# Expert blocks of 32 rows in four column groups, taken in pairs, with four projection tiles in the last stage

## The chip, the core and the metric

The kernel runs on one core of one Trainium2 chip. The metric is the device time of one execution in microseconds. TensorE multiplies matrices into PSUM, VectorE (DVE) and ScalarE (ACT) work element by element and copy, GpSimd (POOL) issues the gathers, and SyncE (SP) issues most transfers. All transfers of the core run on 16 DMA engines that its queues share.

## What is computed

A streaming encoder layer for 1024 prompt frames and 32 sample frames of width 1024 (1056 tokens in nine tiles of 128 rows): a convolution and pooling mixer, then a mixture of 32 experts, then a gate with per-layer embeddings. The experts, cut from the reference:

```
g_sel = argmax(g_logits)                        # one of 4 groups
e_val, e_idx = top_k(e_logits of that group, 2) # two of its 8 experts
gate = softmax(e_val) * g_w
hid = silu(xe @ w_gate[e]) * (xe @ w_up[e])     # 1024 -> 512
y   = hid @ w_down[e]                           # 512 -> 1024
h[token] += gate * y                            # for both experts of a token
...
gate = sigmoid(rmsnorm(x) @ w_ple_gate + b_ple_gate)
x = x + gate * (p @ w_ple_proj)                 # p has 256 columns
return rmsnorm(x)
```

Each token goes to two experts, so 2112 rows are shared out over 32 experts. The weights of one expert are 6.3 MB.

## The kernel before

Four stages follow one another, each a block of programs for the five engines, with a barrier between them.

`front` is the mixer; the change does not touch it. `routing` finds on VectorE, in one long chain of small operations (each waits for the one before by `step`), which token stands in which row of which block; TensorE counts and places them with small matmuls (`count_tokens`, `rank_tokens`, `list_tokens`). Beside that chain TensorE computes the projections p @ w_ple_proj for the nine tiles (`turn_p` transposes, `project` multiplies), ScalarE empties them (`leave_p`, `leave_proj`), and SP stores them to `proj_rows`. The first expert's six pieces of weights are copied from `raw_weights` to `weights` here. Pieces 0 to 2 of the second expert can be loaded only when the projections are done, since they take the place of their operands.

`experts` goes through blocks of rows ("items") in the order of the experts. An item is BLOCK rows of one expert, padded. An expert's weights are six pieces of 1.05 MB: GU 0 to 3 (gate and up) and DOWN 0 and 1. SP loads a piece into one of two raw slots; the load waits until the load before it of the same piece has landed and until the copy of the expert two before has freed the slot. ScalarE copies pieces 0, 2 and 4, VectorE 1, 3 and 5, each when TensorE has used the piece for the last time (`w_used`). An item goes on TensorE in this order: `gate_up`, `turn_x` of the next item, `down` of the item before, `turn_hid`. ScalarE makes silu, copies the transposed x and hidden out of PSUM, copies y out of PSUM and stores it; VectorE multiplies silu by up. GpSimd gathers the rows of the next item. With BLOCK = 64 the array is used in two column groups: `SIDES` is 2, an item's product is computed on 64 rows, and the two groups take one half of the output columns each.

```
BLOCK, SIDES = 64, P // 64
for j in range(SIDES):
    last = pe.matmul(ps_gu[side[j], :, :], x_t[:, c, side[of]], w[:, :, share(D_EXP, j)], ...)
for j in range(SIDES):
    act.dma_start(S.y_rows[bass.ds(i * BLOCK, BLOCK), share(D, j)], y[side[j], :])
```

At the end of `experts` SP loads w_ple_gate (four pieces), the first rows of x2 and proj, and three rows of gains, and waits for the gains; VectorE and ScalarE split w_ple_gate in two parts (`ple_hi`, `ple_lo`). `embedding_gate` is the last stage: GpSimd gathers the y rows of each token, VectorE combines them, TensorE transposes (`turn_h`) and multiplies by w_ple_gate (`product`, three matmuls for each), tile by tile.

## Time and profile before

| what | value |
|---|---|
| three runs | 1223.11, 1224.12, 1226.31 us; median 1224.12 |
| the profiled execution | 1224.08 us, span 1222.0 us |
| PE busy | 1091.6 us (89%), 5269 instructions |
| DVE, ACT, POOL busy | 528.0, 489.6, 240.4 us |
| mean granted TensorE clock | 0.944 of full |
| DMA | 303.45 MB, mean 248 GB/s |

The span is the time from the first to the last instruction. The three longer stretches of it are the mixer up to about 456 us, the experts from 508 to 1079 us, and the last stage from 1092.6 us to the end; the routing lies between the first two. Busy time of an engine is not its peak, and the shares are means over stages with different limits.

### The profile page before, as it was taken

What the parts mean: (1) busy time and instruction counts of PE and PEld (TensorE: products, weight loads), DVE (VectorE), ACT (ScalarE), POOL (GpSimd) and SP (SyncE); (2) the same over time, 40 slices, a digit from 0 to 9 for tenths busy, and PEclk for the clock granted to TensorE, in tenths of its full rate; (3) what the DMA queues carried; (4) which work ended last, traced back from release to release, by engine and by line L of the source; (5) the groups of instructions that cost most, each with busy time, mean ns of one, the idle gap of its engine ahead of it and who ended that gap; (6) DMA issues with size and microseconds to landing.
All of it is one profiled execution on the core that took longest, in us unless ns stands there. A gap on an engine that the chain in (4) does not pass through costs nothing. (4 is left out here: it accounts for less than half of the span.)

```text
span 1222.0 us, 17853 instructions
## 1 busy us (share of the span) xinstructions
PE 1091.6 (89%) x5269; PEld 628.7 (51%) x5270; DVE 528.0 (43%) x687; ACT 489.6 (40%) x667; POOL 240.4 (20%) x280
## 2 busy tenths in 40 slices
PE   3799995689769988899999999999999999949997
PEld 2699995567658764333333333333333333317885
DVE  4458895666832217121321321321221221346886
ACT  4433444433421214343542552552552553523333
POOL 1023564243510011011111111111110110112220
PEclk9899997888969988899999999999999999978999
DMA  6031923201202274699899999999999999984651
GB/s 216 25 106 52 256 68 138 75 35 69 87 18 75 104 283 165 254 395 392 313 395 398 363 397 398 360 397 398 364 397 398 360 397 398 396 346 161 237 190 57
DMA packets 150176, 303.45 MB, mean 248 GB/s; under 512 B 12144, under 2 KB 42896, under 8 KB 150139
## 3 DMA queue, kind: packets, MB, share of 16 engines
q1 hardware_dynamic: 135787, 267.83, 59.8%
q0 software_dynamic: 6512, 22.29, 5.2%
q10 hardware_dynamic: 7840, 12.85, 2.8%
q8 instruction: 22, 0.36, 0.1%
q14 instruction: 15, 0.12, 0.0%
HBM read 262.77 MB, written 40.16 MB: 248 GB/s over the span
## 5 line engine op out<-in xcount | busy, mean ns | idle before, releaser
L1742 PE MATMUL ps_gate_up<-weights,x_turned 128*64 128x512 f32 x1568 | 349.5, 598 | 1.4 <-issue 0.7
L105 ACT COPY weights<-raw_weights 128x2048 f32 (+1 forms) x96 | 180.2, 1899 | 104.3 <-issue 47.4
L105 DVE COPY weights<-raw_weights 128x2048 f32 (+1 forms) x96 | 117.9, 1231 | 228.3 <-PE ps_gate_up L1742 96.4
L1742 PEld LDWEIGHTS ps_gate_up<-weights,x_turned 128*64 128x64 f32 x1568 | 109.5, 137 | 206.9 <-issue 205.8
L1755 PE MATMUL ps_y<-weights,h_turned 128*64 128x512 f32 x784 | 180.7, 603 | 2.4 <-ACT h_turned L1658 2.4
L754 DVE SCALAR_TENSOR_TENSOR taps_bank<-a_ext,par,taps_bank 128x640 f32<-128x640 f32 (+1 forms) x152 | 119.7, 787 | 4.0
L1694 DVE TENSOR_TENSOR hidden<-ps_gate_up,act_gate 128x256 f32<-128x256 f32 x49 | 20.8, 424 | 223.0 <-ACT act_gate L1651 223.0
L395 POOL TENSOR_TENSOR conv_pool_taps<-conv_pool_taps,tap_product 128x640 f32<-128x640 f32 (+1 forms) x64 | 91.7, 1433 | 63.4 <-ACT tap_product L485 57.4
L110 POOL COPY token_ids<-item_tokens 128x1 int32 (+1 forms) x49 | 8.9, 183 | 482.9 <-PE ps_x L1729 457.2
L1755 PEld LDWEIGHTS ps_y<-weights,h_turned 128*64 128x64 f32 x784 | 52.6, 137 | 96.0 <-issue 93.4
L485 ACT ACTIVATE tap_product<-a_ext,par 128x640 f32<-128x640 f32 (+1 forms) x80 | 58.1, 744 | 41.5 <-POOL conv_pool_taps L395 27.5
L113 POOL DMA_INDIRECT x_tokens<-h_rows,token_ids x49 | 63.2, 1289 | 38.7 <-POOL token_ids L110 38.7
L62 PE MATMUL bank<-w_out_hi,o_hi 128*128 128x512 f32 (+1 forms) x144 | 59.0, 410 | 4.6 <-DVE o_lo L892 3.6
L62 PE MATMUL ps_gate<-ple_hi,h3t_hi 128*128 128x512 f32 x144 | 58.3, 405 | 0.0
L64 PE MATMUL ps_gate<-ple_hi,h3t_lo 128*128 128x512 f32 x144 | 57.5, 399 | 0.0
L63 PE MATMUL ps_gate<-ple_lo,h3t_hi 128*128 128x512 f32 x144 | 57.2, 397 | 0.0
L64 PE MATMUL bank<-w_out_hi,o_lo 128*128 128x512 f32 (+1 forms) x144 | 57.0, 396 | 0.0
L63 PE MATMUL bank<-w_out_lo,o_hi 128*128 128x512 f32 (+1 forms) x144 | 56.9, 395 | 0.0
L1651 ACT ACTIVATE act_gate<-ps_gate_up 128x256 f32<-128x256 f32 x49 | 18.6, 379 | 81.5 <-PE ps_gate_up L1742 81.5
L1640 ACT ACTIVATE y_tile<-ps_y 128x512 f32<-128x512 f32 x49 | 29.1, 594 | 53.2 <-PE ps_y L1755 53.2
L1658 ACT ACTIVATE h_turned<-ps_h 128x256 f32<-128x256 f32 x49 | 18.8, 384 | 68.4 <-issue 67.9
L1729 PEld LDWEIGHTS ps_x<-ident,x_tokens 128*128 128x128 f32 x196 | 20.9, 142 | 44.7 <-issue 44.7
(273 smaller groups left out, 1567.2 us busy)
## 6 DMA issues: line engine op xcount, KB each, us to landing
raw_weights<-w_exp_gate SPq DMA_DIRECT2D x128, 512.0 KB, 12.3
raw_weights<-w_exp_up SPq DMA_DIRECT2D x128, 512.0 KB, 12.0
raw_weights<-w_exp_down SPq DMA_DIRECT2D x64, 1024.0 KB, 13.0
y_rows<-y_tile ACTq DMA_DIRECT2D x98, 128.0 KB, 5.4
y_rows<-zero_rows SPq DMA_DIRECT2D x16, 512.0 KB, 6.2
x_rows<-x_tile SPq DMA_DIRECT2D x9, 512.0 KB, 2.6
h_rows<-h_tile SPq DMA_DIRECT2D x9, 512.0 KB, 3.0
proj_rows<-projected SPq DMA_DIRECT2D x9, 512.0 KB, 2.7
```

Source lines behind the costliest of these rows:

```text
L62: pe.matmul(out, x_hi, w_hi, start=start, stop=False)
L63: pe.matmul(out, x_hi, w_lo, start=False, stop=False)
L64: return pe.matmul(out, x_lo, w_hi, start=False, stop=stop)
L105: copy(S.work[s][:, :], raw).then_inc(S.w_ready[s], 1)
L113: pool.indirect_dma_start(out=S.x_tokens[:, :], out_offset=None, in_=S.h2_rows.rearrange("t (h n) -> (t h) n", h=SIDES), in_offset=bass.In ...
L395: pool.tensor_tensor(out, out, of(j + 1), ALU.add).then_inc(product_added, 1)
L485: act.activation(product[j % 2][:, 0:cols.stop - cols.start], a_ext[c][:, cols.start + k:cols.stop + k], ACT.Copy, scale=S.par[:, c, k:k + ...
L754: dve.scalar_tensor_tensor(conv[:, c, cols] if last else acc, src, w, acc, ALU.mult, ALU.add)\
L1640: act.activation(y[:, :], ps_y[:, :], ACT.Copy).then_inc(y_left, 1)
L1729: last = pe.transpose(ps_x[:, k, :], x[:, k * P:(k + 1) * P], S.ident[:, :])
L1742: last = pe.matmul(ps_gu[side[j], :, :], x_t[:, c, side[of]], w[:, :, share(D_EXP, j)], start=(k == 0), stop=(k == KD - 1))
L1755: last = pe.matmul(ps_y[side[j], :], h_t[:, c, side[of]], w[:, share(D, j)], start=(k == 0), stop=(k == KE - 1))
```

## The change

BLOCK becomes 32 and SIDES 4: an item is 32 rows, and four column groups take a quarter of the output columns each, so a matmul has 256 columns instead of 512. The loops over items take two at a time, with two token buffers, two columns of indices and two y tiles, each with its own semaphore. The y tile of an item is stored by one transfer instead of two. The copies of an expert's pieces are shared out anew: ScalarE takes pieces 3 and 4, VectorE 0, 1, 2 and 5, and the order on each engine changes. The first expert's six copies all go to ScalarE. In the routing stage only five tiles are projected; the other four are only transposed, into `p_late`, and w_ple_proj is loaded again at the head of `experts`. Tile 5 is projected after the last item, tiles 6 to 8 at the head of the last stage, where also two of the `ple_lo` splits go.

```diff
-BLOCK, SIDES = 64, P // 64
+BLOCK, SIDES = 32, P // 32
...
+LATE = 5
...
+ON_ACT = (3, 4)
...
-    copy = eng.copy if s in (0, 2, 4) else eng.tensor_copy
+    copy = eng.copy if on_act or (on_act is None and s in ON_ACT) else eng.tensor_copy
     copy(S.work[s][:, :], raw).then_inc(S.w_ready[s], 1)
...
-def gather_tokens(pool, S, i):
-
-    pool.tensor_copy(S.ids[:, :], S.item_tokens[:, bass.ds(i, 1)]).then_inc(S.ids_ready, 1)
-    pool.wait_ge(S.ids_ready, i + 1)
-    pool.sem_inc(S.waits_met, 1)
-    pool.indirect_dma_start(out=S.x_tokens[:, :], out_offset=None,
+def gather_tokens(pool, S, q, b):
+
+    first = type(q) is int and q == 0 and b == 0
+    if first:
+        ids = S.item_tokens[:, 0:1]
+    else:
+        ids = S.ids[:, b:b + 1]
+        pool.tensor_copy(ids, S.item_tokens[:, bass.ds(2 * q + b, 1)]).then_inc(S.ids_ready, 1)
+        pool.wait_ge(S.ids_ready, 2 * q + b)
+        pool.sem_inc(S.waits_met, 1)
+    pool.indirect_dma_start(out=S.x_tokens[b][:, :], out_offset=None,
                             in_=S.h2_rows.rearrange("t (h n) -> (t h) n", h=SIDES),
-                            in_offset=bass.IndirectOffsetOnAxis(ap=S.ids[:, :], axis=0)).then_inc(S.x_gathered, 16)
...
+def gate_lo(dve, S, s):
+
+    dve.tensor_tensor(S.ple_lo[s][:, :], S.raw[:, 0, s, :], S.ple_hi[s][:, :].bitcast(F32), ALU.subtract).then_inc(S.ple_split, 1)
+
+
+def late_project(pe, S, t, ps):
+
+    pe.wait_ge(S.proj_w_loaded, 32)
+    for h in range(2):
+        for k in range(PLE // P):
+            half = slice(h * 512, (h + 1) * 512)
+            last = pe.matmul(ps[:, half], S.p_late[:, t - LATE, k, :], S.late_w[:, k, half], start=(k == 0), stop=(k == PLE // P - 1))
+    last.then_inc(S.late_projected, 1)
+
+
+def late_leave(act, S, t, ps):
+
+    act.wait_ge(S.late_projected, t - LATE + 1)
+    act.activation(S.late_rows[t - LATE], ps, ACT.Copy).then_inc(S.late_left, 1)
...
+                for t in range(LATE):
                     store(t)
-                sp.wait_ge(projected, 2 * T)
+                sp.wait_ge(projected, 2 * LATE)
+                sp.wait_ge(p_turned, T)
                 for s in (0, 1, 2):
                     load_piece(sp, S, s, 1, 1, slice(1, 2))
-                store(T - 1)
                 sp.wait_ge(S.y_cleared, 16 * (ITEMS * BLOCK // P - EXPERTS * BLOCK // P) + 16)
...
+                first_copy = lambda s: copy_piece(act, S, 0, s, None, on_act=True)
                 leave_p(0)
                 leave_p(1)
-                for t in range(T):
-                    if t == 2:
-                        copy_piece(act, S, 0, GU[0], None)
-                        act.wait_ge(to_exp, 1)
-                        act.activation(g4[:, :, :], g4[:, :, :], ACT.Exp).then_inc(exp_ready, 1)
-                        copy_piece(act, S, 0, GU[2], None)
-                    if t == 4:
-                        act.wait_ge(to_exp, 2)
-                        act.activation(m2[:, :], m2[:, :], ACT.Exp).then_inc(exp_ready, 1)
-                        copy_piece(act, S, 0, DOWN[0], None)
-                    leave_proj(t)
-                    if t + 2 < T:
-                        leave_p(t + 2)
+                leave_proj(0)
+                leave_p(2)
+                first_copy(GU[0])
+                leave_proj(1)
+                leave_p(3)
+                act.wait_ge(to_exp, 1)
+                act.activation(g4[:, :, :], g4[:, :, :], ACT.Exp).then_inc(exp_ready, 1)
+                first_copy(GU[1])
+                leave_proj(2)
+                leave_p(4)
+                first_copy(GU[2])
+                leave_proj(3)
+                leave_p(5)
+                first_copy(GU[3])
+                first_copy(DOWN[0])
+                first_copy(DOWN[1])
+                act.wait_ge(to_exp, 2)
+                act.activation(m2[:, :], m2[:, :], ACT.Exp).then_inc(exp_ready, 1)
+                leave_proj(4)
+                for t in range(6, T):
+                    leave_p(t)
...
                     turn_p(t + 1)
                     project(t)
+                turn_p(5)
                 pe.wait_ge(to_place, 1)
                 list_tokens(0)
                 pe.wait_ge(to_place, 2)
                 list_tokens(1).then_inc(placed, 1)
-                turn_p(5)
                 project(4)
                 pe.wait_ge(to_place, 3)
                 pe.matmul(flat_tot[:, 0:ITEMS + 1], owners[:, :], S.ident[:, 0:ITEMS + 1], start=True, stop=True).then_inc(placed, 1)
-                for t in range(5, T):
-                    if t + 1 < T:
-                        turn_p(t + 1)
-                    project(t)
+                for t in range(6, T):
+                    turn_p(t)
...
-                for s in (GU[1], GU[3], DOWN[1]):
-                    copy_piece(dve, S, 0, s, None)
-
...
+                sp.dma_start(S.late_w[:, :, :], ple_proj).then_inc(S.proj_w_loaded, 16)
...
+                def gather(q, b):
+                    pool.wait_ge(S.x_gathered[b], q * 16)
+                    pool.wait_ge(x_turned, item(q - 1, b) + 1)
                     pool.sem_inc(S.waits_met, 1)
-                    gather_tokens(pool, S, i)
-
-                gather(1)
-                with pool.Fori(1, n_last) as i:
-                    gather(i + 1)
+                    gather_tokens(pool, S, q, b)
+
+                gather_tokens(pool, S, 0, 1)
+                with pool.Fori(0, end) as q:
+                    for b in range(2):
+                        gather(q + 1, b)
...
+                def leave_y(q, b):
+                    act.wait_ge(w_used[DOWN[1]], item(q, b) + 1)
+                    act.wait_ge(y_stored[b], q * 16 + 16)
+                    act.activation(y[b][:, :], ps_y[:, :], ACT.Copy).then_inc(y_left, 1)
+
+                def store_y(q, b):
+                    i = item(q, b)
                     act.wait_ge(y_left, i + 2)
-                    for j in range(SIDES):
-                        act.dma_start(S.y_rows[bass.ds(i * BLOCK, BLOCK), share(D, j)], y[side[j], :])\
-                           .then_inc(y_stored, 16)
-
-                def iteration(i, first=False, final=False):
+                    act.dma_start(S.y_rows[bass.ds(i * BLOCK, BLOCK), :].rearrange("r (s n) -> s r n", s=SIDES), y[b][:, :])\
+                       .then_inc(y_stored[b], 16)
...
                     act.activation(act_g[:, :], ps_gu[:, 0, :], ACT.Silu).then_inc(silu_ready, 1)
                     if not final:
                         leave_x(i + 1)
+                        take(expert_of(act, i + 1), e, GU[3:4], i + 1)
                     if not first:
+                        leave_y(*before(q, b))
                         take(e, expert_of(act, i - 1), DOWN[0:1], i)
-                        leave_y(i - 1)
                     act.wait_ge(hid_turned, i + 1)
                     act.activation(h_t[:, :, :], ps_h[:, :, :], ACT.Copy).then_inc(ht_ready, 1)
+                    if not first:
+                        store_y(*before(q, b))
...
-                def iteration(i, first=False, final=False):
+                def iteration(q, b, first=False, final=False):
+                    i = item(q, b)
                     e = 0 if first else expert_of(dve, i)
-                    if not final:
-                        later = expert_of(dve, i + 1)
-                        take(later, e, GU[1:2], i + 1)
                     dve.wait_ge(silu_ready, i + 1)
                     dve.tensor_tensor(hid[:, :], ps_gu[:, 1, :], act_g[:, :], ALU.mult).then_inc(hid_ready, 1)
                     if not final:
-                        take(later, e, GU[3:4], i + 1)
+                        take(expert_of(dve, i + 1), e, GU[0:3], i + 1)
                     if not first:
                         take(e, expert_of(dve, i - 1), DOWN[1:2], i)
...
-                for n, s in enumerate((2, 3)):
+                    dve.wait_ge(S.proj_stored[j], 16 * len(range(j, LATE, SLOTS)))
+                for n, s in enumerate((0, 1)):
                     dve.wait_ge(S.raw_loaded[s], LANDED[s] * EXPERTS + 16)
                     dve.wait_ge(w_ready[s], EXPERTS)
                     dve.tensor_copy(S.ple_hi[s][:, :], S.raw[:, 0, s, :]).then_inc(S.ple_split, 1)
                     dve.wait_ge(S.ple_split, 2 * n + 1)
-                    gate_lo(s)
-                for s in (0, 1):
-                    dve.wait_ge(S.ple_hi_ready, s + 1)
                     dve.wait_ge(w_ready[DOWN[s]], EXPERTS)
-                    gate_lo(s)
+                    gate_lo(dve, S, s)
...
+                def iteration(q, b, first=False, final=False):
+                    i = item(q, b)
+                    gate_up(i, 0 if first else expert_of(pe, i), first)
+                    if not final:
+                        turn_x(*after(q, b))
+                    if not first:
+                        down(i - 1, expert_of(pe, i - 1))
                     turn_hid(i)
...
+                down(item(end, 1), EXPERTS - 1)
+                late_project(pe, S, LATE, ps_late)
...
+                late_leave(act, S, LATE + 1, ps_g[1][:, :])
+                late_leave(act, S, LATE + 2, ps_h1)
                 to_hi(0)
+                late_leave(act, S, LATE + 3, ps_g[1][:, :])
                 square3(0)
...
+                gate_lo(dve, S, 2)
+                gate_lo(dve, S, 3)
+                dve.wait_ge(S.ple_split, 6)
...
+                late_project(pe, S, LATE + 1, ps_g[1])
+                late_project(pe, S, LATE + 2, ps_h1)
                 turn_h(0, 0)
                 turn_h(0, 1)
+                pe.wait_ge(S.late_left, 2)
+                late_project(pe, S, LATE + 3, ps_g[1])
                 for t in range(LAST):
+                    if t == 0:
+                        pe.wait_ge(S.ple_split, 6)
+                    if t == 1:
+                        pe.wait_ge(S.late_left, 4)
                     if t >= 2:
...
+                    if t == 0:
+                        pe.wait_ge(S.late_left, 3)
                     turn_h(t + 1, 0)
```

Three places in the order of instructions follow. A row is the line of the code, the operation and its tiles (a digit behind a tile's name is its buffer), and the shape that it writes. The first is TensorE, one item of the loop over items, before:

```order
L1742 MATMUL ps_gate_up<-weights0,x_turned 64x512 x4
L1742 MATMUL ps_gate_up<-weights1,x_turned 64x512 x4
L1742 MATMUL ps_gate_up<-weights2,x_turned 64x512 x4
L1742 MATMUL ps_gate_up<-weights3,x_turned 64x512 x4
...
L1729 MATMUL ps_x<-ident,x_tokens 128x128 x4
...
L1755 MATMUL ps_y<-weights4,h_turned 64x512 x4
L1755 MATMUL ps_y<-weights5,h_turned 64x512 x4
L1762 MATMUL ps_h<-ident,hidden 128x128 x2
```

and of the change, the first of the loop's two items:

```order
L1790 MATMUL ps_gate_up<-weights0,x_turned 32x256 x8
L1790 MATMUL ps_gate_up<-weights1,x_turned 32x256 x8
L1790 MATMUL ps_gate_up<-weights2,x_turned 32x256 x8
L1790 MATMUL ps_gate_up<-weights3,x_turned 32x256 x8
...
L1777 MATMUL ps_x<-ident,x_tokens1 128x128 x2
...
L1803 MATMUL ps_y<-weights4,h_turned 32x256 x8
L1803 MATMUL ps_y<-weights5,h_turned 32x256 x8
L1810 MATMUL ps_h<-ident,hidden 128x128
```

A piece's products go from four of 64x512 to eight of 32x256, and the transposes from four and two to two and one; the order of the kinds stays. The second place is ScalarE, the part of the loop's item behind silu (`act_gate`), before:

```order
L1651 ACTIVATE act_gate<-ps_gate_up 128x256
...
L1635 ACTIVATE x_turned<-ps_x 128x512
...
L105 COPY weights4<-raw_weights 128x2048
...
L1640 ACTIVATE y_tile<-ps_y 128x512
...
L1643 DMA y_rows<-y_tile 64x512
...
L1658 ACTIVATE h_turned<-ps_h 128x256
```

and of the change, the same part of an item with the y tile 1:

```order
L1696 ACTIVATE act_gate<-ps_gate_up 128x128
...
L1679 ACTIVATE x_turned<-ps_x 128x256
...
L107 COPY weights3<-raw_weights 128x2048
...
L1684 ACTIVATE y_tile1<-ps_y 128x256
...
L107 COPY weights4<-raw_weights 128x2048
...
L1704 ACTIVATE h_turned<-ps_h 128x128
...
L1689 DMA y_rows<-y_tile1 4x32x256
```

The copy of x and then of piece 3 now stand behind silu, y leaves PSUM ahead of the copy of piece 4, and the store, one of 4x32x256 in place of two of 64x512, stands behind the copy of hidden. The third place is SP, from the last stores of projections to the first loads of the expert stage's loop, before:

```order
L1257 DMA proj_rows<-projected2 128x1024
L1257 DMA proj_rows<-projected0 128x1024
L1257 DMA proj_rows<-projected1 128x1024
L89 DMA raw_weights<-w_exp_gate 128x2x512
L89 DMA raw_weights<-w_exp_up 128x2x512
...
L1257 DMA proj_rows<-projected2 128x1024
...
L89 DMA raw_weights<-w_exp_gate 128x2x512
L89 DMA raw_weights<-w_exp_up 128x2x512
```

and of the change:

```order
L1286 DMA proj_rows<-projected2 128x1024
L1286 DMA proj_rows<-projected0 128x1024
L1286 DMA proj_rows<-projected1 128x1024
L91 DMA raw_weights<-w_exp_gate 128x2x512
L91 DMA raw_weights<-w_exp_up 128x2x512
...
L1629 DMA late_ple_proj<-w_ple_proj 128x2x1024
...
L91 DMA raw_weights<-w_exp_gate 128x2x512
L91 DMA raw_weights<-w_exp_up 128x2x512
```

Ahead of the six loads (two of them shown) five stores stand instead of eight, the store behind them is gone, and one load of w_ple_proj stands ahead of the loop's.

## Rows read from the trace of the kernel before

**Rows 1.** Windows: span, busy us (instructions) by engine, granted clock, DMA share, GB/s.

```profile
508.00:1079.00 571.00, 565.71 (x2630) 191.39 (x2630) 135.24 (x142) 261.62 (x288) 70.21 (x96) 0.99 1.02 384
595.00:610.00 15.00, 15.00 (x74) 5.06 (x72) 5.33 (x5) 9.50 (x9) 1.59 (x2) 1.00 0.82 283
610.00:625.00 15.00, 15.00 (x74) 5.09 (x72) 4.61 (x6) 9.66 (x10) 2.80 (x4) 1.00 1.05 399
...
1030.00:1060.00 30.00, 30.00 (x142) 10.05 (x140) 8.21 (x8) 16.77 (x17) 3.76 (x5) 1.00 1.04 397
```

**Rows 2.** Timeline of TensorE, one item: start us, us, engine, line, operation.

```profile
546.02 7.09 PE L1742 MATMUL ps_gate_up<-weights,x_turned 128*64 128x512 f32 x32
...
553.03 0.66 PE L1729 MATMUL ps_x<-ident,x_tokens 128*128 128x128 f32 x4
...
553.62 3.65 PE L1755 MATMUL ps_y<-weights,h_turned 128*64 128x512 f32 x16
...
557.21 0.44 PE L1762 MATMUL ps_h<-ident,hidden 128*128 128x128 f32 x2
...
557.57 7.09 PE L1742 MATMUL ps_gate_up<-weights,x_turned 128*64 128x512 f32 x32
```

**Rows 3.** Costliest groups of the page: line, engine, operation, count | busy, mean ns | idle.

```profile
L105 ACT COPY weights<-raw_weights 128x2048 f32 (+1 forms) x96 | 180.2, 1899 | 104.3 <-issue 47.4
L105 DVE COPY weights<-raw_weights 128x2048 f32 (+1 forms) x96 | 117.9, 1231 | 228.3 <-PE ps_gate_up L1742 96.4
...
L1640 ACT ACTIVATE y_tile<-ps_y 128x512 f32<-128x512 f32 x49 | 29.1, 594 | 53.2 <-PE ps_y L1755 53.2
```

**Rows 4.** Timeline of SP's issues: start us, us.

```profile
503.13 0.38 SPq L89 DMA_DIRECT2D raw_weights<-w_exp_gate  x1
...
1075.13 2.00 SPq L1606 DMA_DIRECT2D g_final_rows<-g_final  x1
```

**Rows 5.** The transfers of line 1606, the last is g_final: time to landing.

```profile
DMA to landing us min/median/max: 16.6/16.6/17.0
```

**Rows 6.** The chain that ended last, at its start: start us, us, what.

```profile
1092.62 0.81 issue
```

**Rows 7.** The page's DMA packets and queues: packets, MB, share of 16 engines.

```profile
DMA packets 150176, 303.45 MB, mean 248 GB/s; under 512 B 12144, under 2 KB 42896, under 8 KB 150139
...
q0 software_dynamic: 6512, 22.29, 5.2%
q10 hardware_dynamic: 7840, 12.85, 2.8%
```

**Rows 8.** Window of the zeroing of y_rows, columns as in rows 1.

```profile
125.00:152.00 27.00, 27.00 (x168) 26.29 (x167) 24.01 (x28) 11.18 (x17) 14.81 (x10) 1.00 1.00 282
```

**Rows 9.** Timeline of SP: its first and its last issues.

```profile
0.78 0.40 SPq L238 DMA_DIRECT2D mixer<-x_prompt  x1
...
10.17 0.34 SPq L259 DMA_DIRECT2D param_rows<-w_dw  x1
...
1219.38 0.98 SPq L1843 DMA_DIRECT2D y_sample<-weights  x2
```

**Rows 10.** Timeline of TensorE in the routing stage.

```profile
483.38 1.35 PE L1385 MATMUL ps_items<-at_item,row_token_part 128*64 128x65 bf16 x72
...
484.94 3.60 PE L1363 MATMUL ps_proj<-ple_proj,p_turned 128*128 128x512 f32 x8
...
499.51 3.60 PE L1363 MATMUL ps_proj<-ple_proj,p_turned 128*128 128x512 f32 x8
```

**Rows 11.** Timeline of VectorE in the routing stage, its copies.

```profile
485.85 3.51 DVE L105 COPY weights<-raw_weights 128x2048 f32<-128x2048 f32 x3 [0.15 <-DVE m L1430]
```

**Rows 12.** Timeline of TensorE around the start of the last stage.

```profile
1079.96 5.35 PE L1755 MATMUL ps_y<-weights,h_turned 128*64 128x512 f32 x16 [2.36 <-ACT h_turned L1658]
...
1101.37 1.12 PE L2036 MATMUL ps_h3t<-ident,mixer 128*128 128x128 f32 x4 [16.05 <-DVE mixer L1952]
```

**Rows 13.** Timeline of VectorE, the last stage's first operation.

```profile
1097.97 0.75 DVE L1942 SCALAR_TENSOR_TENSOR mixer<-mixer,gates 128x512 f32<-128x512 f32 x1 [6.79 <-DMA mixer<-y_rows,out_rows]
```

161 lines of the change are left out of this document (87 added, 74 removed).

## Prediction

> **What bounds the kernel now.** I read the windows first. From 508 to 1079 us TensorE is busy 565.7 of 571 us, and the DMA engines stand at a share of 1.02 and 384 GB/s [rows 1]. So two resources are nearly full at once in the expert stage, and neither number alone says which one sets its end. The timeline of one 64-row block shows TensorE's side: the gate/up products start at 546.02, the transposes of x at 553.03, the down products at 553.62, the transpose of hidden at 557.21 and the next block's gate/up at 557.57: 7.01 + 0.59 + 3.59 + 0.36 = 11.55 us [rows 2]. There are 49 blocks (49 copies of y_tile [rows 3]), and 49 x 11.55 = 566: TensorE never waits there. The stretches show the other side: where an expert of three blocks is worked on the DMA drops (283 GB/s at a share of 0.82 from 595 to 610 us), since both raw slots are full; elsewhere it runs flat at 397 to 399 GB/s and a share of 1.04 to 1.05 [rows 1]. I take 397 GB/s, 24.8 per DMA engine, as full.
>
> The weight stream restarts at 503.13 (the first of six issues that wait for the projections, and after which all goes in one chain) and ends with the landing of g_final, issued at 1075.13 and landed 17.0 us later, at 1092.1; the last stage's first work follows at 1092.62 [rows 4 to 6]. In between it moves 187 pieces of 1.049 MB, 4.2 MB of rows and 97 block transfers of 0.262 MB: 225.7 MB, 569 us at 397 GB/s out of 589. Only 20 us of slack: **a kernel that makes TensorE faster here can win those 20 us and what its stream saves in bytes, and no more.** Behind 1092.62 come 129.4 us that are TensorE's ps_gate products.
>
> **The change part by part.** The sum is made against the profiled execution: span 1222.0, its own time 1224.08, 2.1 more; the median of the three runs is 1224.12, so nothing has to be shifted.
>
> *Fewer padded rows.* The routing of these inputs, worked out from the reference, gives expert counts that make 49 blocks of 64 rows (the count that the trace has) and 82 blocks of 32. A block's gate/up now has 64 instructions of 256 columns instead of 32 of 512. In the trace 32 of them take 7.01 us [rows 2], 0.219 each with two column groups running side by side; that is 0.427 us alone, so half as many columns take 0.213. With four side by side: 64 x 0.213 / 4 + 0.18 = 3.6; down, half of that, 1.9; two transposes 0.36, one 0.25: 6.1 us. 82 x 6.1 = 500 us instead of 566. No row has four column groups. The ends are 6.1 and, if only two ran side by side, 11.2; I take 6.1, since two run without any loss. The chain gate/up, silu, hidden (0.38 + 0.42 before, on half the elements now) fits under the transposes and down, 2.2 us. Copies per expert are four on VectorE (4 x 1.23 = 4.9) and two on ScalarE (3.8) [rows 3]; they lie under the products. So TensorE needs 500 us, and the stream decides.
>
> *What the stream carries.* From the restart: 196.1 MB of pieces, 1.05 of the reloaded projection weights, 3.7 of rows for the last stage: 200.8 MB, 506 us at 397 GB/s. Gathers: 81 of 0.131 MB, 27 us. Each of these spreads over 16 engines. Stores of y: 82 of 0.131 MB in rows of 1 KB. The price of a packet: 98 stores with 6272 packets of 2 KB took 2.8% of 16 engines' span, 547 us of engine time, 87 ns each; the zeroing of y_rows goes in 512-byte packets at 282 GB/s and a share of 1.00, 29 ns each [rows 7, 8]. A 1 KB packet between them: 48 ns. Over 16 engines that makes 82 x 8 x 0.048 = 31 us and a stream of 564 us.
>
> *But the new store does not look as if it spread over 16.* Its target is written out as 4 x 32 x 256, where before two stores had 64 x 512. The packet counts show what the first dimension does. ScalarE's queue has 7840 packets for 98 stores: 80 each, 64 rows and 16 completions, one for each engine. SP's queue: of 12144 packets under 512 B, 1568 are these completions, 1072 those of 67 gathers, 2304 the 16- and 128-byte rows of the routing weights and biases; 7200 are left for SP's 456 issues [rows 7, 9]. Sixteen each would be 7296. The missing 96 come out exactly if an issue uses the largest number of engines up to 16 that divides its rows: 31 rows of w_dw one engine (15 missing), five single rows one each (75), six issues of 30 or 15 rows 15 each (6). A store whose first dimension is 4 then uses 4 engines. That they are the same four each time no row shows; I take it, since nothing in the program would turn them. The Trainium skill says this outright (DMA: Bandwidth & Descriptors, "Why a DMA increments its semaphore by 16 and not by 1"): the slowest dimension of both patterns decides, and the largest k up to 16 that divides both is taken, on the lowest-numbered engines; by that rule k is 4 here, and the trace's counts agree.
>
> On those four engines a store is 32 packets, 1.53 us, 82 of them 125 us instead of 31. Every piece of weights needs all sixteen engines, and at most six pieces are under way, so the slowest engine paces the stream: 506 + 27 + 125 = **658 us**, where before it was 589. What hides it: nothing, since TensorE's 500 us lie below. TensorE will now wait; after a wait of 2.36 us its last down products took 5.35 us at a low clock instead of 3.65 [rows 2, 12]. One such loss per expert is 32 x 1.7 = 54 us on 500, still below 658.
>
> *The head.* Four of nine projections leave the routing stage: TensorE's last project row runs to 503.1, and each takes 3.6 us [rows 10]. The six issues then wait for project(4) and the last transposes. Before, project(3) and list_tokens stand ahead of project(4), which ended at 488.5 [rows 10]; behind it now come three transposes, each with a ScalarE copy. Six first copies on ScalarE (6 x 1.9, three more than before) stand ahead of the last copies of projections and bring it to 489. VectorE loses 3.5 us of copies [rows 11], and its chain begins about 3.5 us earlier, but TensorE's first counting waits for project(1), so about 1.8 of it count. list_tokens has 144 matmuls instead of 72 in 1.35 us [rows 10], +1. Restart of the stream at 490: **-13**, and the stage behind starts at 493.5 instead of 507.
>
> *The tail.* The last stage starts at 490 + 658 + 2 (landing) = 1150 instead of 1092.6. TensorE has two late projections ahead of its first transposes: 16 instructions, part at the low clock, about 9 us in the 8.8 us that the first transposes now wait for the gathers of y (1101.37 less 1092.62 [rows 6, 12]). VectorE's two ple_lo (2 x 2.3) fit in the 5.4 us ahead of its first combine at 1097.97 [rows 13]. The third late projection, 3.4 us, lies ahead of the first gate products, which in turn find the clock up and save 1.8. **+2**. The remaining tiles are paced by TensorE as before.
>
> Sum: 1150 + 129.4 + 2 = 1281 of span, 1283 of time; when four engines alone are full the memory is less loaded, which I allow 3 us for: **1280**.
>
> **The rivals.** *Stores are spread, by more engines or by four that change, or their packets overlap the loads on the same engine.* Then the stream is 564 us and ends at 1056: 1056 + 131.4 + 2.1 = 1190, faster. For it: no row shows an issue with a first dimension of 4, and the share of 1.04 says that packets overlap a little. Against: the exact 96. It decides where the stores cost the busiest engine 65 us instead of 125: there the result is no change. 16 in 100, 1180 to 1210.
>
> *The four engines are partly relieved*, their packets 5% faster than at full load: 658 becomes 625 to 640, time 1245 to 1265: 10 in 100 with the values down to 1232.
>
> *Column groups do not run four at once.* At 11.2 us a block TensorE needs 918 us, time near 1540. The Trainium skill (TensorE: Matmul & The Clock Gate, "Measured speedup vs the span model") has three column groups at 2.38 times, not 3. As a mechanism of this kernel, a loss of that size on the products' 5.1 us makes the block 7.45 us and 82 of them 611: it would stay below the stream's 658, and cost the gain only if the stores are spread (then 490 + 624 + 133 = 1247). Together 4 in 100.
>
> **How the numbers follow.** Stores on four engines, 1262 to 1298 (48 ns may be 42 to 53, and the restart may be off by 4 us): 70 in 100. With the relief case the range 1232 to 1298 holds 80. A measurement of this kernel tells 0.3% (3.7 us) from no change. Faster 16, same 2, slower 82 in 100.
>
> **What the profile would show.** ScalarE's queue with 36 packets for each of 82 stores (32 rows and 4 completions): 2952. DMA share in the expert stage about 0.86 instead of 1.02 and some 335 GB/s, with TensorE waiting for raw_weights by way of the copies. The first raw_weights issue of the second group near 490, the last stage's start near 1150, and 131 us behind it. If I see a share above 1 and 397 GB/s, the stores are spread and I am wrong by 90 us; if TensorE is busy without a gap, the column groups are what I mis-sized.

## The result: 1263.4 us against 1223.6 us, and the profile after

The changed kernel takes 1263.41 us (median of four runs, 1262.63 to 1264.50), the kernel before 1223.61 us beside it: 1.0318 times as long, interval 1.0300 to 1.0335. The forecast was 1280, range 1232 to 1298. The profiled execution has a span of 1262.0 us.

The windows of the changed kernel, columns as in [rows 1]:

```profile
505.00:1000.00 495.00, 448.07 (x6806) 221.90 (x6801) 138.92 (x169) 177.04 (x324) 94.44 (x137) 0.95 0.96 351
508.00:1079.00 571.00, 512.82 (x7730) 252.47 (x7722) 160.90 (x194) 203.33 (x369) 106.33 (x156) 0.94 0.96 351
...
1030.00:1060.00 30.00, 29.45 (x471) 14.93 (x462) 5.96 (x8) 9.49 (x20) 5.04 (x8) 0.99 0.98 355
```

Over the same 571 us as in [rows 1] TensorE is busy 512.8 us instead of 565.7, at a granted clock of 0.94 instead of 0.99, and the DMA moves 351 GB/s instead of 384. TensorE has time to spare and the stream has become slower. What TensorE's time is spent on, from the costliest groups of the page, columns as in [rows 3]:

```profile
L1790 PE MATMUL ps_gate_up<-weights,x_turned 128*32 128x256 f32 x5248 | 333.6, 398 | 66.6 <-DVE weights L107 42.3
...
L107 DVE COPY weights<-raw_weights 128x2048 f32 x124 | 147.7, 1226 | 129.6 <-PE ps_y L1803 64.4
...
L107 ACT COPY weights<-raw_weights 128x2048 f32 (+1 forms) x68 | 129.0, 1900 | 118.6 <-DMA raw_weights<-w_exp_up 97.2
```

The gate/up products wait 66.6 us in all, most of it for copies of weights on VectorE; ScalarE's copies wait for raw_weights to land (97.2 of the 118.6 us that it is idle ahead of them). Before, TensorE hardly waited in this stage [rows 1]. One item on TensorE's timeline, as in [rows 2]:

```profile
842.82 3.66 PE L1790 MATMUL ps_gate_up<-weights,x_turned 128*32 128x256 f32 x64
...
846.41 0.44 PE L1777 MATMUL ps_x<-ident,x_tokens 128*128 128x128 f32 x2
...
846.78 1.93 PE L1803 MATMUL ps_y<-weights,h_turned 128*32 128x256 f32 x32
...
848.64 0.33 PE L1810 MATMUL ps_h<-ident,hidden 128*128 128x128 f32 x1
...
848.90 1.29 PE L1790 MATMUL ps_gate_up<-weights,x_turned 128*32 128x256 f32 x20
```

One item of 32 rows takes 848.90 - 842.82 = 6.08 us: four column groups run side by side. The stream's two ends on SP's timeline, as in [rows 4], and the landing of the last piece, as in [rows 5]:

```profile
491.26 0.38 SPq L91 DMA_DIRECT2D raw_weights<-w_exp_gate  x1
...
1110.35 1.40 SPq L1649 DMA_DIRECT2D g_final_rows<-g_final  x1
```

```profile
DMA to landing us min/median/max: 9.4/9.5/17.4
```

It runs from 491.26 to 1110.35 + 17.4 = 1127.8, 636.5 us. Then the last stage, from the chain that ended last, as in [rows 6]:

```profile
1128.63 0.80 issue
...
1129.72 2.38 issue
...
1142.17 3.44 PE ps_gate L136 x8
```

It starts at 1128.63 and takes 133.4 us; the third late projection lies on its chain with 3.44 us. The page's queues, as in [rows 7]:

```profile
q0 software_dynamic: 6528, 20.19, 4.8%
q10 hardware_dynamic: 10824, 10.75, 2.4%
```

ScalarE's queue has 10824 packets for 82 stores: 132 each, that is 128 rows of 1 KB and 4 completions.

### The profile page after: what moved, and what is told of

Its sections match the earlier page's. It is cut to its first block and busy times, and to the rows that moved or that the text cites. A ratio compares the mean times of both kernels' runs of the same rounds, so it can differ in the third digit from the quotient of the medians.

```text
span 1262.0 us, 30535 instructions
## 1 busy us (share of the span) xinstructions
PE 1066.8 (85%) x10813; PEld 701.2 (56%) x10814; DVE 561.7 (45%) x751; ACT 448.4 (36%) x767; POOL 282.0 (22%) x346
## 3 DMA queue, kind: packets, MB, share of 16 engines
q10 hardware_dynamic: 10824, 10.75, 2.4%
## 5 line engine op out<-in xcount | busy, mean ns | idle before, releaser
L1790 PE MATMUL ps_gate_up<-weights,x_turned 128*32 128x256 f32 x5248 | 333.6, 398 | 66.6 <-DVE weights L107 42.3
L1790 PEld LDWEIGHTS ps_gate_up<-weights,x_turned 128*32 128x32 f32 x5248 | 159.0, 113 | 211.8 <-DVE weights L107 83.7
L107 DVE COPY weights<-raw_weights 128x2048 f32 x124 | 147.7, 1226 | 129.6 <-PE ps_y L1803 64.4
L107 ACT COPY weights<-raw_weights 128x2048 f32 (+1 forms) x68 | 129.0, 1900 | 118.6 <-DMA raw_weights<-w_exp_up 97.2
L1803 PE MATMUL ps_y<-weights,h_turned 128*32 128x256 f32 x2624 | 167.1, 397 | 4.2 <-ACT h_turned L1704 4.2
L1803 PEld LDWEIGHTS ps_y<-weights,h_turned 128*32 128x32 f32 x2624 | 79.3, 113 | 66.8 <-issue 22.0
L120 POOL DMA_INDIRECT x_tokens<-h_rows,token_ids x81 | 95.1, 1174 | 63.7 <-POOL token_ids L117 47.2
L1684 ACT ACTIVATE y_tile<-ps_y 128x256 f32<-128x256 f32 x82 | 31.2, 381 | 115.3 <-PE ps_y L1803 112.8
L63 PE MATMUL bank<-h_hi,w_in_hi_g 128*128 128x384 f32 (+2 forms) x96 | 34.3, 357 | 9.2 <-ACT sigmoid_gate L478 5.0
L1777 PE MATMUL ps_x<-ident,x_tokens 128*128 128x128 f32 x164 | 37.4, 311 | 5.1 <-PEq L1280 4.9
```

Of the source, the lines that this page charges most:

```text
L63: pe.matmul(out, x_hi, w_hi, start=start, stop=False)
L107: copy(S.work[s][:, :], raw).then_inc(S.w_ready[s], 1)
L120: pool.indirect_dma_start(out=S.x_tokens[b][:, :], out_offset=None, in_=S.h2_rows.rearrange("t (h n) -> (t h) n", h=SIDES), in_offset=bass ...
L1684: act.activation(y[b][:, :], ps_y[:, :], ACT.Copy).then_inc(y_left, 1)
L1777: last = pe.transpose(ps_x[:, k, :], S.x_tokens[b][:, k * P:(k + 1) * P], S.ident[:, :])
L1803: last = pe.matmul(ps_y[side[j], :], h_t[:, c, side[of]], w[:, share(D, j)], start=(k == 0), stop=(k == KE - 1))
```

## The experiments

Each was timed beside the kernel before on the same chip, on three chips in all; the median of the kernel before was 1224.57 us (e1_flat to e4_before4), 1224.84 (e5_early, e6_64, e8_double, e9_head) and 1224.74 (e7_split, e10_gains). The diffs show the lines that matter; the counts of `y_stored` follow the number of transfers. The theory: **(A)** the store of 4x32x256 uses four DMA engines, and since each piece of weights needs all sixteen, the four pace the stream. The rivals: **(B)** something on TensorE or in the new order of the copies slows it; **(C)** the scattered rows of 1 KB in memory cost it, however many engines carry them. A fourth stands behind the results: **(D)** the narrow store lands late, ScalarE waits for it before it refills the y tile, and the copies that free the raw slots come late.

### Where the y tile goes

**e1_flat** changes the target of the changed kernel's store; its rows lie permuted inside each block.

```diff
-  act.dma_start(S.y_rows[bass.ds(i * BLOCK, BLOCK), :].rearrange("r (s n) -> s r n", s=SIDES), y[b][:, :])
+  act.dma_start(S.y_rows[bass.ds(i * BLOCK, BLOCK), :].rearrange("r (s n) -> (r s) n", s=SIDES), y[b][:, :])
```

> The changed kernel with one edit: the y tile goes to 128 contiguous pieces of 1 KB (a target of 128x256 in place of 4x32x256), so each block's y lies permuted and the output is not the reference's; the bytes, the 1 KB packets and the number of issues stay. Theory A, the 4 engines: the stream of the changed kernel took 636.5 us (491.26 to 1127.8), of which 533 are weights and gathers at 397 GB/s, so a store cost 1.26 us on the busiest engines; spread over 16 it costs a quarter, the stream is 559 us, and the time falls to 1186 us (1178 to 1196); ScalarE's queue then has 82 x (128 + 16) = 11808 packets. Rival B, the store is not what slows the stream (TensorE's own waits or the new order of the copies do): 1263 us within 5. Rival C, the scattered 1 KB rows in memory cost it, not the engines: also fast here, 1186.

Measured 1204.71 us (1201.24 to 1207.40), 0.9837 of before (0.9798 to 0.9875). **e2_four** keeps the addresses and splits the transfer; `y_stored` counts 64 for a block.

```diff
-  act.dma_start(S.y_rows[bass.ds(i * BLOCK, BLOCK), :].rearrange("r (s n) -> s r n", s=SIDES), y[b][:, :])
+  for j in range(SIDES):
+      act.dma_start(S.y_rows[bass.ds(i * BLOCK, BLOCK), share(D, j)], y[b][side[j], :])
```

> The changed kernel with one edit: the y tile is stored by four transfers of 32x256, to the same scattered addresses as in the changed kernel; the output is the reference's. Theory A: each spreads over 16 engines, time 1186 to 1192 us (three more issues of about 1 us each on ScalarE for a block lie beside the products), packets 82 x (128 + 64) = 15744 in ScalarE's queue. Rival B: 1263. Rival C, the scattered rows: 1263, since the addresses are those of the changed kernel.

Measured 1207.45 us (1205.59 to 1207.55), 0.9849 of before (0.9819 to 0.9880). **e3_two** goes the other way.

```diff
-  act.dma_start(S.y_rows[bass.ds(i * BLOCK, BLOCK), :].rearrange("r (s n) -> s r n", s=SIDES), y[b][:, :])
+  for j in range(2):
+      act.dma_start(S.y_rows[bass.ds(i * BLOCK, BLOCK), j * 512:(j + 1) * 512].rearrange("r (s n) -> s r n", s=2),
+                    y[b][64 * j:64 * j + 64, :])
```

> The changed kernel with one edit: the y tile is stored by two transfers of 2x32x256. Theory A: two engines for each, so the busiest engine has 64 packets for a block instead of 32, 82 x 64 x 39 ns = 205 us instead of 103 on a stream of 533: time 1263 + 102 = 1365 us (1340 to 1385), if it is the same two engines for both; packets 82 x (128 + 4) = 10824. If the two transfers took different engines, it would stay near 1263. Rivals B and C: 1263.

Measured 1375.14 us (1371.98 to 1377.79), 1.1221 of before (1.1182 to 1.1261). And **e4_before4** puts the narrow first dimension into the kernel before, whose blocks, copies and column groups are untouched.

```diff
-  act.dma_start(S.y_rows[bass.ds(i * BLOCK, BLOCK), share(D, j)], y[side[j], :])
+  act.dma_start(S.y_rows[bass.ds(i * BLOCK, BLOCK), share(D, j)].rearrange("(r a) n -> a r n", a=4), y[side[j], :])
```

> The kernel before with one edit: each of its two stores of 64x512 goes to a target of 4x16x512 (rows in another order inside a block, so the output is not the reference's); bytes, packets and issues stay. Theory A: 49 x 2 x 16 packets of 2 KB on the busiest engine instead of a quarter of them: at 87 ns 136 us instead of 34, and by what the changed kernel showed of a packet (39 ns of the 48 reckoned) 83 more rather than 102; the 20 us of slack that the stream had take a part: time 1224 + 63 to 102, I take 1300 us. ScalarE's queue then has 98 x (64 + 4) = 6664 packets. Rivals B and C: 1224.

Measured 1295.32 us (1293.82 to 1296.45), 1.0573 of before (1.0540 to 1.0607).

ScalarE's queue in the four, in this order:

```profile
q10 hardware_dynamic: 11808, 10.75, 2.6%
```

```profile
q10 hardware_dynamic: 15744, 10.77, 2.8%
```

```profile
q10 hardware_dynamic: 10824, 10.75, 2.2%
```

```profile
q10 hardware_dynamic: 6664, 12.85, 2.6%
```

11808 = 82 x (128 + 16), 15744 = 82 x (128 + 4 x 16), 10824 = 82 x (128 + 2 x 2), 6664 = 98 x (64 + 4): the completions count the engines, and each count is what the first dimension says (128, 32, 2 and 4). The stretch from 505 to 1000 us of the same four, columns as in [rows 1]:

```profile
505.00:1000.00 495.00, 473.16 (x7400) 238.67 (x7396) 150.33 (x183) 192.95 (x353) 112.63 (x149) 0.99 1.03 389
550.00:600.00 50.00, 48.53 (x772) 24.43 (x767) 15.36 (x19) 18.68 (x35) 12.50 (x16) 1.00 0.92 343
```

```profile
505.00:1000.00 495.00, 464.18 (x7320) 236.45 (x7322) 150.40 (x183) 188.62 (x351) 96.11 (x150) 1.00 1.02 386
```

```profile
505.00:1000.00 495.00, 390.95 (x5701) 194.45 (x5704) 119.48 (x145) 148.27 (x272) 71.30 (x116) 0.94 0.84 301
```

```profile
505.00:1000.00 495.00, 453.57 (x2058) 152.46 (x2060) 100.67 (x107) 198.03 (x222) 51.10 (x78) 0.95 0.96 347
```

The rates are 389, 386 and 301 GB/s against 351 in the changed kernel, which moves the same bytes, and 347 in e4_before4 against 384 in the kernel before [rows 1]. e2_four has the addresses of the changed kernel and is 56 us faster, so C falls. e4_before4 has nothing else of the change and loses 71 us, so B falls as the cause. D is read from what ScalarE waits for ahead of `y_tile`, from 505 to 1000 us, in the changed kernel, e3_two and e4_before4 (us in total, times, longest):

```profile
ACT y_tile L1684 <- DMA y_rows<-y_tile: 2.5, 1, 2.5
```

```profile
ACT y_tile L1684 <- DMA y_rows<-y_tile: 162.5, 49, 6.5
```

```profile
ACT y_tile L1640 <- DMA y_rows<-y_tile: 30.4, 11, 5.0
```

In the changed kernel ScalarE hardly waits for a store, so D falls there, and in e4_before4 its waits are less than half of the 71 us. In e3_two it waits so for most of the blocks: the later landings hold up ScalarE, and SP waits 202 us in the whole run for a free raw slot, against 33 in the changed kernel. So e3_two adds a second cost to the first, and prices a packet only roughly. Its stream runs from 492.77 to 1216.52 + 18.9, 742.6 us, 106.1 more than in the changed kernel for 82 x 32 = 2624 more packets on the busiest engines: 40 ns for a packet of 1 KB. The changed kernel by itself gives much the same: 636.5 less 533 us of weights and gathers at 397 GB/s leaves 103.5 for its 2624 packets, 39 ns. Against the spread stores it is less: 62.2 us more stream than in e1_flat (574.3 us) for 24 x 82 = 1968 more packets, 32 ns, since the stream of e1_flat holds stretches of full slots that the changed kernel partly covers. **So a packet of 1 KB added 32 to 40 ns.** Had the two transfers of e3_two taken different pairs of engines, the busiest would have carried what it does in the changed kernel; that it took 112 us longer says that they share theirs. For 2 KB, e4_before4 gives 655.7 us of stream less 536 (212.9 MB at 397 GB/s), 119.6 for 1568 packets, 76 ns at most; the 66.7 us more than the kernel before, for 1176 more packets, make 57.

My figure for the spread stores was too low: 1186 expected, 1205 and 1207 measured. The stream of e1_flat took 574.3 us (490.45 to 1048.24 + 16.5), not 559. Of these 15 us the windows show 10 between 505 and 1000 us (389 instead of 397 GB/s), 7 of them between 550 and 600 us, at 343 GB/s and a share of 0.92. In such stretches SP waits for raw slots. From its waits in e1_flat and in the changed kernel (waiting line, whom for: us in total, times, longest):

```profile
SPq L86 <- DVE weights L107: 69.4, 15, 15.0
...
SPq L86 <- ACT weights L107: 31.1, 11, 5.2
```

```profile
SPq L86 <- DVE weights L107: 28.9, 8, 9.7
SPq L86 <- ACT weights L107: 4.0, 2, 2.5
```

100 us of waits for a free raw slot against 33; most of them cost nothing, since other loads are under way. I read it so: when the stream is fast, experts of many blocks hold it up now and then, and in the changed kernel the slow stream covers more of that. It moves 342 GB/s from 550 to 600 us, close to its own mean of 351. e8_double below bears it out. A slow stream alone doesn't remove the waits: e3_two, with the slowest, has the most.

### The parts of the change

**e5_early** is e2_four with LATE = 9: projections 5 to 8 and their stores return to the routing stage. The load of w_ple_proj at the head of `experts`, tile 5's projection behind the last item and the three at the head of the last stage are gone.

```diff
-LATE = 5
+LATE = 9
...
                 for t in range(6, T):
                     turn_p(t)
+                    project(t - 1)
+                project(T - 1)
...
-                late_project(pe, S, LATE + 1, ps_g[1])
-                late_project(pe, S, LATE + 2, ps_h1)
...
-                late_project(pe, S, LATE + 3, ps_g[1])
```

> The kernel of e2_four (four stores of 32x256 for a block) with the late projections undone: all nine tiles are projected in the routing stage as before, none in the last stage. My step on the head and the tail: four projections of 3.6 us push the restart of the stream from 493.1 to 503 to 507 us, and the stream, which sets the end, moves whole; the last stage loses the third late projection, 3.4 us on its chain: 1206 + 10 to 14 - 4 = 1214 us (1211 to 1219). Rival: TensorE, not the stream, sets the end of the expert stage, and the copies that it waits for are there as early as before: 1206 or 1203.

Measured 1218.31 us (1217.35 to 1223.65), 0.9951 of before (0.9936 to 0.9967). The medians are 10.9 us apart. SP's first raw_weights issue of the second group stands at 507.70 instead of 493.13; from there to the landing of g_final it is 578.9 us here and 578.6 in e2_four; the last stage takes 131.2 us instead of 133.4. So the stream moved as a block. Of the 14.6 us between the two restarts 1.3 are the mixer's, which no edit touches and which doesn't take the same time in every execution. TensorE's first transposes of the routing stage, in e2_four and in e5_early:

```profile
459.53 1.09 PE L1393 MATMUL ps_pt<-ident,p_rows 128*128 128x128 f32 x4 [1.58 <-PEq L256]
```

```profile
460.85 1.09 PE L1396 MATMUL ps_pt<-ident,p_rows 128*128 128x128 f32 x4 [1.77 <-PEq L256]
```

From there to the restart it is 33.6 us in e2_four and 46.9 in e5_early. So the late projections are worth 13.3 us there, and 13.3 - 2.2 = 11.1 answers to the 10.9.

**e6_64** puts the blocks of 64 rows into that.

```diff
-BLOCK, SIDES = 32, P // 32
+BLOCK, SIDES = 64, P // 64
-ITEMS = EXPERTS + MAX_EXTRA
+ITEMS = EXPERTS + MAX_EXTRA + 1
```

> The kernel of e5_early with blocks of 64 rows again (two column groups, 256 ... 512 columns, two stores of 64x512 for a block), but with the pairs, the double buffers and the new shares of the copies kept; 49 blocks make 25 pairs, so one block is empty. My view: TensorE has 50 x 11.55 = 578 us against a stream of about 570 to 589, so both end close together and the time is that of before, 1226 us (1220 to 1236); the difference to e5_early, about 11 us, is then what the smaller blocks are worth. Rival: the double buffers and the new shares of the copies made the gain of e2_four: then 1214, as e5_early.

Measured 1232.39 us (1231.87 to 1232.50), 1.0058 of before (1.0041 to 1.0075). The window from 600 to 1000 us in e6_64 and in e5_early:

```profile
600.00:1000.00 400.00, 400.00 (x1870) 134.67 (x1868) 121.83 (x126) 151.13 (x183) 70.93 (x69) 1.00 1.03 385
```

```profile
600.00:1000.00 400.00, 373.86 (x5877) 189.09 (x5881) 130.45 (x155) 158.34 (x285) 78.81 (x119) 1.00 1.03 390
```

With 64 rows TensorE is busy 400.0 of 400 us, with 32 rows 373.9. The difference in time is 14.1 us, but it isn't all the smaller blocks: e6_64 carries an empty fiftieth block, which the kernel gives to the last expert, so it stands behind all others. The stream of e6_64 lands at 1093.97 us (1076.97 + 17.0), TensorE's last down products end at 1092.60, and the last stage starts only at 1097.85, when the last y tile is stored. Without the empty block the landing would set that start, so the block costs at most 3.9 us, and the smaller blocks are worth at least some 10 us by this estimate; no run took it out. The pairs and the new shares of the copies gave the stream nothing: with 64-row blocks it takes 590.2 us (503.81 to 1093.97) against 589 before. The last stage takes 132.3 us instead of 129.4, and the kernel is 7.6 us slower than before.

**e7_split** changes the shares of the copies in e2_four.

```diff
-ON_ACT = (3, 4)
+ON_ACT = (2, 3, 4)
-                        take(expert_of(dve, i + 1), e, GU[0:3], i + 1)
+                        take(expert_of(dve, i + 1), e, GU[0:2], i + 1)
-                        take(expert_of(act, i + 1), e, GU[3:4], i + 1)
+                        take(expert_of(act, i + 1), e, GU[2:4], i + 1)
```

> The kernel of e2_four with the copies of a half of gate/up shared otherwise: ScalarE takes pieces 2, 3 and 4, VectorE 0, 1 and 5 (in e2_four ScalarE 3 and 4, VectorE 0, 1, 2 and 5). I costed the new shares of the copies at nothing since they lie beside the products and the stream decides. By that 1206 us, within 4 either way, though TensorE's waits for copies will move (23 us of waits for VectorE's copies in e2_four). Rival: the copies' order sets when raw slots come free, so that the stream loses where a copy is late: then slower by 5 us or more, since ScalarE's third copy (1.9 us) stands ahead of y's way out of PSUM.

Measured 1209.47 us (1205.82 to 1211.30), 0.9870 of before (0.9847 to 0.9893), against 0.9849 for e2_four: no difference that these runs can tell (counted from the start of the routing stage as in e5_early, the two profiles take 749.3 and 746.1 us), though from 505 to 1000 us VectorE is busy 118.6 us instead of 150.4 and ScalarE 232.5 instead of 188.6.

**e8_double** stores every y tile of e1_flat twice.

```diff
+  for rows in (S.y_rows, S.y_more):
+      act.dma_start(rows[bass.ds(i * BLOCK, BLOCK), :].rearrange("r (s n) -> (r s) n", s=SIDES), y[b][:, :])
```

> The kernel of e1_flat with every y tile stored twice, the second time to memory of its own (128x256 each, over 16 engines). Is the DMA stream still what sets the end once the stores are spread? If so, 82 x 8 packets of 1 KB at 39 to 48 ns on each engine add 26 to 31 us, less the 10 to 14 us in which the raw slots were full and the queues idle: 1205 + 15 to 31, I take 1228 us. If TensorE or the copies set it by now: 1205 to 1210.

Measured 1223.09 us (1221.32 to 1226.75), 0.9981 of before (0.9966 to 0.9996): 18.4 us more than e1_flat. Its window:

```profile
550.00:600.00 50.00, 48.61 (x775) 24.73 (x771) 15.31 (x19) 19.19 (x37) 12.68 (x15) 1.00 0.99 369
```

369 GB/s where e1_flat had 343: a part of the new bytes fits in the free time there, and the rest, 595.4 us of stream against 574.3, goes on the end. The stream still decides, with a little slack in one place.

### A faster version

**e9_head** moves the third late projection of e2_four ahead of the first transposes.

```diff
                 late_project(pe, S, LATE + 1, ps_g[1])
                 late_project(pe, S, LATE + 2, ps_h1)
+                late_project(pe, S, LATE + 3, ps_g[0])
                 turn_h(0, 0)
                 turn_h(0, 1)
-                pe.wait_ge(S.late_left, 2)
-                late_project(pe, S, LATE + 3, ps_g[1])
```

> The kernel of e2_four with the projection of tile 8 moved from behind the first transposes of the last stage to ahead of them, into the PSUM tile that the first products take later; TensorE waits there for the gathers anyway. In e2_four it lies on the chain with 3.44 us: 1206 - 3 = 1203 us. If the gathers come earlier than its end it gives less, and at most it is as e2_four.

Measured 1204.10 us (1203.34 to 1208.60), 0.9825 of before (0.9808 to 0.9841). The last stage takes 131.4 us in its profile instead of 133.4, but the interval overlaps that of e2_four, so the gain is not settled. The chain says why it is at most 2 and not 3.4: all three late projections are on it now.

```profile
1075.27 5.58 PE ps_gate L136 x8
1080.85 3.43 PE ps_h3t L136 x8
```

They start at the low clock: TensorE stood idle for 7.25 us ahead of them, the granted clock over the first is 0.66 (a mean of the two levels) and 1.00 over the second, 5.58 us against 3.43. The profile is of the slowest of the four runs, 1208.60 us, in which the mixer was late: the routing stage starts at 460.95.

**e10_gains** adds to e9_head that the three rows of gains are loaded ahead of SP's loop.

```diff
                 sp.dma_start(S.late_w[:, :, :], ple_proj).then_inc(S.proj_w_loaded, 16)
+                for rows, src in zip((S.g_ple_rows, S.b_ple_rows, S.g_final_rows), gains):
+                    sp.dma_start(rows[:, :], src.partition_broadcast(P)).then_inc(S.ple_rows_loaded, 16)
```

> The kernel of e9_head with the three loads of gains (1.57 MB) moved from the end of SP's list to the head of the expert stage, ahead of its loop. If the stream sets the end and has free time around 550 to 600 us, where the raw slots are full (311 GB/s in e9_head), the bytes are carried there for nothing and the end comes 1.57 MB / 397 GB/s = 4 us earlier: 1204 - 4 = 1200 us. If TensorE's start is held up by them and stays behind, they give less: 1204.

Measured 1200.36 us (1197.59 to 1201.81), 0.9804 of before (0.9784 to 0.9823). The stretch from 550 to 600 us now carries 354 GB/s. The step from e9_head is of the size expected (3.7 us in the medians), but its intervals overlap too. Counted from the start of the routing stage (460.95 and 456.95) the two profiles take 745.8 and 741.5 us, 4.3 less for e10_gains; e9_head by the same count is 0.3 under e2_four. What is settled is that this version beats both kernels: 24.4 us under the one before, 63 us under the changed one.

## Why the prediction was right

Step by step, forecast and measured:

| step | forecast | measured |
|---|---|---|
| an item of 32 rows on TensorE | 6.1 us | 6.08 us |
| the store of y | 4 engines | 4 completions each, 10824 packets |
| what a 1 KB packet adds | 48 ns | 32 to 40 ns |
| restart of the stream | 490 | 491.26 |
| the stream | 658 us | 636.5 us |
| start of the last stage | 1150 | 1128.63 |
| the last stage | 131.4 us | 133.4 us |
| time | 1280 us | 1263.4 us |

**The mechanism held.** The store's first dimension confines it to four engines, which e1_flat, e2_four and e4_before4 show from three sides (e3_two goes the same way, with ScalarE's waits added), and the stream that waits for those engines sets the end: in the changed kernel g_final lands at 1127.8 and the last stage starts at 1128.63. By the rule of the Trainium skill (DMA: Bandwidth & Descriptors, "Why a DMA increments its semaphore by 16 and not by 1") k is 16, 16, 2 and 4 in the four experiments; the completions agree in all. That it is always the same engines, which I had taken without a row, is borne out by e3_two for two transfers of one block; that no more than four are used over all blocks follows from the cost, since stores that wandered would have loaded the engines as the spread ones do.

**The term that was mis-sized is the price of a 1 KB packet**: "A 1 KB packet between them: 48 ns". I had put it between the 29 ns of 512 bytes and the 87 ns of 2 KB [rows 7, 8], both taken from engine time. Measured in the same way it was nearly right: 2.4% of 16 engines' 1262.0 us over 82 x 128 packets are 46 ns. But a packet added less to the stream than the time that it was under way, 39 ns by the same 533 us of weights and gathers. The 8 to 9 ns make some 21 us, the whole distance between 658 and 636.5, and put the time at the lower end of the 1262 to 1298 that I gave this case; 39 lies outside the 42 to 53 that it allowed for. The cause stays open. Packets overlap a little on a full engine (the share of 1.04, which I had named under the rival of the spread stores), and 46 / 1.04 is 44, which is a part. The stream of 636.5 us also lies inside the rival of the relieved engines (625 to 640), but the loads' packets don't show relief: from 505 to 1000 us SP's queue took 85.9% of 16 engines for 67586 packets, 101 ns each as a mean over all engines, against 97 in e1_flat (91.8%, 74971). So the time is right by the mechanism, and its place near the edge is this term; the 3 us for a less loaded memory no run shows either.

**The column groups.** 64 products of 256 columns take 3.59 us (842.82 to 846.41), where by [rows 2] they would take 13.6 one after another: 3.8 times. The late projections bear the single rate out, eight products of 512 columns in 3.44 us, 0.43 each. The Trainium skill (TensorE: Matmul & The Clock Gate, "Measured speedup vs the span model") has 2.38 for three groups, which by the prediction's estimate would have made the block 7.45 us; the trace doesn't agree, here four lose almost nothing. (That rival's 624 us isn't worked out anywhere; its own 82 x 7.45 is 611.)

**The head** came as forecast, 491.26 for 490; counted from the first transposes of the routing stage (456.19 before, 457.64 in the changed kernel) the restart comes 13.3 us earlier (33.6 for 46.9), the 13 of the forecast. e5_early shows that the late projections are all of it, and that they cost 2.2 behind. **The tail** was 2 us worse: I had the 3.4 us of the third late projection balanced in part by a clock that is up, and took the gathers' start as unmoved. The chain has 2.38 us of issue ahead of the gather where before it had 0.96, and the first combine stands 6.63 us behind the start of the stage (1135.26 less 1128.63, from VectorE's timeline below) instead of 5.35.

```profile
1135.26 0.75 DVE L2000 SCALAR_TENSOR_TENSOR mixer<-mixer,gates 128x512 f32<-128x512 f32 x1 [2.08 <-DMA mixer<-y_rows,out_rows]
```

**The signs I gave in advance** were half wrong. The count of packets was a slip: 36 mixes the 32 rows that one engine carries with the four completions of the whole store; the queue has 128 + 4. The rate and the share came out as 351 GB/s and 0.96, not 335 and 0.86. The rate follows from the cheaper packet. The share does not. My 0.86 left out that a full engine stands at 1.04; with it my own terms give 0.89. And with four engines full, at 1.04, a mean of 0.96 leaves 0.93 for the other twelve, whose 533 us of work in 636.5 would make 0.87. Packets there seem to take longer than their work; which wait that is, no view of these runs shows.

**The rivals.** Spread stores were forecast at 1190 and measured, in e1_flat and e2_four, at 1205 and 1207: for the most part the 15 to 17 us are stretches with full raw slots (10 us in e1_flat by its windows; its last stage, 135.2 us, adds 4), which my 564 us of stream left out, though [rows 1] had such a drop in the kernel before. Had the stores been spread, that omission would have been the error of the prediction.

## What to carry to other kernels

Look at the first dimension of a transfer on both sides before merging several into one: one issue instead of four saved ScalarE 0.7 us a block (1.05 against 1.77 us of issue on the timelines of the changed kernel and of e2_four), beside other work, and cost the stream 58 us (636.5 against 578.6). The one issue of e1_flat, with a target of 128x256, takes 0.35 us. When a load stream needs all engines, price every small transfer by its packets on the busiest engine and not by its bytes over sixteen; the completions in a queue's packet count tell how many engines it has. And when one resource is made to wait, ask which waits it hides: here the slow stream covered stretches of full slots that take some 10 us as soon as it is mended.

## What the runs showed of the hardware

- A 1 KB packet on a full engine was 46 ns under way (2.4% of 16 engines' time in the changed kernel) and added 32 to 40 ns to the stream: 32 from 8 to 32 of them a block (62.2 us for 1968), 39 by the changed kernel alone, 40 from 32 to 64 (106.1 us for 2624, with ScalarE's waits for the stores in it). One of 2 KB added 57 to 76 ns (e4_before4).
- The mean DMA share hardly shows that four of sixteen engines pace the rest: 0.96 at 351 GB/s against 1.03 at 389 GB/s (e1_flat) for the same bytes. With two engines it falls to 0.84 at 301 GB/s. The rate is the better sign.
- Two transfers issued one behind the other with two completions each share their engines (e3_two: 1375.14 us; on different pairs the load of the busiest engine would be that of the changed kernel, 1263.4).
- Issuing a store of 128 KB took ScalarE 1.05 us with a target of 4x32x256 and 0.35 us with one of 128x256 (e1_flat).
- Four column groups of 32 rows and 256 columns work at 3.8 times the rate of one (3.59 us against 13.6 worked out from two groups; one group alone was not run).
